# Reordering the pieces of an encoder block's input projection

**Trace summary.** One profiled execution on the slowest core, in us unless ns is written; L12 is line 12 of the kernel. 1 busy time (PEld: TensorE's weight loads), 2 busy tenths in 40 slices (PEclk: granted clock), 3 DMA queues, 4 the chain that ended last, 5 costly groups with the idle time before them and its releaser, 6 DMA issues.

```text
span 190.3 us, 2742 instructions; the slowest of 8 cores (188.2 to 190.3 us)
## 1 busy us (share of the span) xinstructions
PE 179.3 (94%) x984; PEld 147.5 (78%) x984; DVE 157.2 (83%) x211; ACT 147.1 (77%) x224; POOL 5.3 (3%) x10
## 2 busy tenths in 40 slices
PE   7899799999977999999999999999999999999980
PEld 7899568788846667788878888888888888888880
DVE  0479984789679999998999999999959998599522
ACT  3599746969378889999689999998799777996112
POOL 0000005000000000000000000000000000000030
PEclk9999999999999999999999999999999999999996
DMA  5999999999999999829999999999999999980003
GB/s 151 230 297 293 322 303 327 315 305 317 300 346 332 305 295 308 294 63 228 305 345 332 314 319 330 333 354 326 276 343 334 343 318 360 313 344 17 3 0 110
DMA packets 16158, 52.56 MB, mean 276 GB/s; under 512 B 1680, under 2 KB 2064, under 8 KB 16144
## 3 DMA queue, kind: packets, MB, share of 16 engines
q1 hardware_dynamic: 16000, 52.12, 86.1%
q10 hardware_dynamic: 144, 0.26, 0.4%
HBM read 51.85 MB, written 0.52 MB: 275 GB/s over the span
## 4 chain that ended last, share of the span: by engine, by line
PE 58%; DMA 14%; DVE 13%; ACT 7%; SPq 3%; issue 3%; ACTq 0%
PE ps L538 18%; PE ps L540 17%; PE ps L539 17%; DMA w_raw<-w_out 10%; DMA w_raw<-xkv 4%; DVE w_lo L1096 3%; DVE w_lo L1093 3%; ACT x_hi L892 2%; SPq L510 2%; PE ps L806 2%; ACT x_sq L886 1%; DVE negmax L1216 1%; ACT w_hi L877 1%; DVE x_sq L1107 1%; DVE turned L1236 1%
## 5 line engine op out<-in xcount | busy, mean ns | idle before, releaser
L1096 DVE TENSOR_TENSOR w_lo<-w_raw,w_hi 128x1024 fp32r<-128x1024 f32 (+1 forms) x58 | 62.6, 1108 | 5.7 <-ACT w_hi L877 4.9
L877 ACT CAST w_hi<-w_raw 128x1024 fp32r<-128x1024 f32 (+1 forms) x58 | 54.5, 966 | 11.8 <-DMA w_raw<-w_in 7.7
L1096 DVE TENSOR_TENSOR late_lo<-late_raw,w_hi 128x1024 fp32r<-128x1024 f32 x24 | 27.9, 1218 | 4.2 <-ACT w_hi L877 4.0
L538 PE MATMUL ps<-w_hi,uT_hi 128*128 128x512 f32 (+1 forms) x72 | 26.7, 371 | 0.0
L540 PE MATMUL ps<-w_hi,uT_lo 128*128 128x512 f32 (+1 forms) x72 | 26.4, 367 | 0.0
L877 ACT CAST w_hi<-late_raw 128x1024 fp32r<-128x1024 f32 x24 | 24.2, 1057 | 2.4 <-PE ps L540 2.4
L538 PE MATMUL ps<-w_hi,x1T_hi 128*128 128x512 f32 x64 | 25.2, 394 | 0.0
L540 PE MATMUL ps<-w_hi,x1T_lo 128*128 128x512 f32 x64 | 25.0, 390 | 0.0
L539 PE MATMUL ps<-w_lo,x1T_hi 128*128 128x512 f32 x42 | 16.3, 389 | 0.0
L539 PE MATMUL ps<-late_lo,uT_hi 128*128 128x512 f32 (+1 forms) x44 | 15.9, 362 | 0.0
L540 PEld LDWEIGHTS ps<-w_hi,uT_lo 128*128 128x128 f32 x72 | 13.5, 188 | 2.4
(11 more groups left out here) (154 smaller groups left out, 333.2 us busy)
## 6 DMA issues: line engine op xcount, KB each, us to landing
w_raw<-w_up SPq DMA_DIRECT2D x21, 512.0 KB, 18.8
late_raw<-w_down SPq DMA_DIRECT2D x19, 512.0 KB, 15.1
w_raw<-w_in SPq DMA_DIRECT2D x16, 512.0 KB, 16.4
w_raw<-w_down SPq DMA_DIRECT2D x13, 512.0 KB, 17.1
w_raw<-w_out SPq DMA_DIRECT2D x8, 512.0 KB, 19.8
w_raw<-xkv SPq DMA_DIRECT2D x8, 384.5 KB, 8.6
early_raw<-w_up SPq DMA_DIRECT2D x6, 512.0 KB, 13.9
late_raw<-w_up SPq DMA_DIRECT2D x5, 512.0 KB, 10.5
```

The lines of the kernel that those rows point to most:

```text
L538: nc.tensor.matmul(out, a_hi, b_hi, start=first, stop=False, skip_group_check=shared)
L877: ins = nc.scalar.copy(hi(n), raw(n))
L1096: ins = nc.vector.tensor_tensor(lo(n), raw(n), hi(n).bitcast(F32), ALU.subtract)
```

**Starting point.**

| what | value |
|---|---|
| time, median of 3 runs | 192.47 us (192.44 to 194.08) |
| profiled execution, its own time | 192.09 us |
| its span (slowest core, core 4) | 190.3 us |
| TensorE busy | 179.3 us (94%) |
| VectorE busy | 157.2 us (83%) |
| ScalarE busy | 147.1 us (77%) |
| DMA | 52.56 MB, mean 276 GB/s |
| 28 to 48 us: TensorE, VectorE, ScalarE busy | 19.92, 14.59, 15.73 of 20 us |
| 56 to 65 us: TensorE, VectorE, ScalarE busy | 6.71, 8.88, 6.90 of 9 us |
| 65 to 75 us: TensorE, VectorE, ScalarE busy | 10.00, 9.98, 9.13 of 10 us |

**Reference program.**

```python
h = rms_norm(x, norm_attn_g)
proj = h @ w_in                     # 1024 -> qa 512 | ka 128 | va 128 | qb 512 | kb 512 | vb 512
qa = rope_2d_axial(rms_norm(qa, q_norm_g), s)
ka = rope_2d_axial(rms_norm(ka, k_norm_g), s)
ya = global_gqa_attention(qa, ka, va)                        # group A
yb = neighbourhood_attention(qb, kb, vb, nat_rel_bias, rows) # group B
y = jnp.concatenate([rms_norm(ya, out_norm_a_g), rms_norm(yb, out_norm_b_g)], axis=-1)
x = x + y @ w_out
u = jnp.square(jax.nn.relu(rms_norm(x, norm_mlp_g) @ w_up))
return rms_norm(x + u @ w_down, final_norm_g)
```

**Modification.** The pieces of w_in get a new order: the first piece of B's values (two of its eight row blocks) is loaded and used behind the fourth tile of x; A's query pieces alternate with B's query and key pieces, and A's last query piece is used behind B's last. The three other value pieces follow. TensorE makes the high passes of both halves of a query or value piece before their low passes. A's keys are scaled, squared and normed while the projection runs; A's queries are normed by themselves, later. On ScalarE the third and fourth value pieces are cast behind the turned queries and keys of B, the roots for A's queries and the load of the exponential's table. On VectorE A's queries are scaled ahead of the first row maxima and rotated behind them. A's keys are turned before its queries. The gain of x comes in a DMA of its own rather than as a last column of each row of x. One PSUM bank changes its user.

```diff
+KV_PIECE = [0, 1, 2, 3, 5, 6, 7, 8]
+V_PIECE = [4, 21, 22, 23]
+QK_PIECE = [9, 10, 11, 12, 14, 16, 18, 19]
+QA_PIECE = [13, 15, 17, 20]
+OUT = 2 * DT + 2 * QA_PIECES
...
-QB_BANK, KB_BANKS, STAT_BANK, VB_BANKS = 5, (3, 4), 6, (6, 7)
+QB_BANK, KB_BANKS, VB_BANKS = 5, (3, 4), (6, 7)
+STAT_BANK, WARM_BANK = QA_BANK, VB_BANKS[0]
...
-            for n in range(IN_KV, IN_QA):
-                load_piece(n)
-            for n in range(IN_QA, IN_QK):
-                load_piece(n)
-            for n in range(IN_QK, IN_QK + 4):
+            for n in range(0, QA_PIECE[3]):
                 load_piece(n)
             sp.dma_start(tables[:, :], tables_c).then_inc(tables_landed, 16)
-            for n in range(IN_QK + 4, IN_V):
-                load_piece(n)
+            load_piece(QA_PIECE[3])
             sp.dma_start(ident[:, :], ident_c).then_inc(ident_landed, 16)
-            load_piece(IN_V)
-            load_piece(IN_V + 1)
+            load_piece(V_PIECE[1])
...
             sp.wait_ge(x_ms_ready, 1)
+            load_piece(V_PIECE[2])
             load_bias(0)
-            load_piece(IN_V + 2)
+            load_piece(V_PIECE[3])
             load_bias(1)
-            load_piece(IN_V + 3)
...
+            for k in range(4):
+                project_x(k)
+            first_values()
+            for k in range(4, DT):
+                project_x(k)
+            for k in range(3):
+                project_qk(k)
+            mean_squares_x()
+            project_qk(3)
+            pe.wait_ge(x_rms_ready, 1)
+            for i in range(3):
+                project_qa(i)
+                project_qk(4 + i)
+            project_qk(7)
+            project_qa(3)
...
-            values_in(0)
-            values_in(1)
+            values_in(2)
             pe.wait_ge(ident_landed, 16)
             pe.wait_ge(qkb_ready, 3)
             turn(PREP_QB, lambda j: qkb[:, 0, j * P:(j + 1) * P])
             for prep in (PREP_KB0, PREP_KB1):
                 turn(prep, lambda j: qkb[:, 1 + j % 2, (2 * (prep - PREP_KB0) + j // 2) * P:
                                          (2 * (prep - PREP_KB0) + j // 2 + 1) * P])
-            values_in(2)
             values_in(3)
+            values_in(4)
             pe.wait_ge(prep_lo, PREP_KB0 + 1)
             scores(0)
-            values_in(4)
+            values_in(5)
             scores(1)
-            values_in(5)
+            values_in(6)
             pe.wait_ge(prep_lo, PREP_KB1 + 1)
             pe.wait_ge(max_ready, 2)
             scores(2)
             turn_probs(0)
-            values_in(6)
+            values_in(7)
             pe.wait_ge(max_ready, 4)
+            pe.wait_ge(keys_turned, 1)
+            turn(PREP_KA, lambda j: pj_kv[:, j * KV:j * KV + KVH * HD])
             pe.wait_ge(queries_turned, 1)
             turn(PREP_QA, lambda j: pj_q[:, j * P:(j + 1) * P])
-            pe.wait_ge(keys_turned, 1)
-            turn(PREP_KA, lambda j: pj_kv[:, j * KV:j * KV + KVH * HD])
             turn_probs(1)
-            values_in(7)
 
             pe.wait_ge(max_ready, 6)
             scores(3)
-            pe.wait_ge(prep_lo, PREP_KA + 1)
+            turn_probs(2)
+            pe.wait_ge(prep_lo, PREP_QA + 1)
             scores(4)
-            turn_probs(2)
             values_b(0)
             pe.wait_ge(max_ready, 8)
             scores(5)
...
+            act.dma_start(norm_gain[:, :], norm_gain_in).then_inc(norm_gain_landed, 16)
...
+            def scale_kv(t):
                 nc.scalar.mul(pj_kv[:, t * KV:(t + 1) * KV], ps[KVA_BANKS[t // 2]][:, t % 2 * KV:(t % 2 + 1) * KV],
                               rstd[:, t:t + 1]).then_inc(pj_ready, 1)
-            split(IN_QK + 3)
+
+            act.wait_ge(rstd_ready, 1)
+            scale_kv(0)
+            scale_kv(1)
+            split(14)
+            scale_kv(2)
+            scale_kv(3)
+            split(15)
+            act.wait_ge(pj_ready, TILES)
+            nc.scalar.activation(rt[:, 0, AH * HD:].rearrange("p (t h d) -> p t h d", h=KVH, d=HD), key_part(pj_kv),
+                                 ACT.Square).then_inc(head_sq_ready, 1)
+            splits(16, 18)
+
+            act.wait_ge(hss_ready, 1)
+            nc.scalar.activation(hrms[:, AH:], hss[:, AH:], ACT.Sqrt, bias=eps[:, 0:1], scale=1.0 / HD).then_inc(
+                hrms_ready, 1)
+            splits(18, 22)
+
+            act.wait_ge(w_used, QK_PIECE[-1] + 1)
+            for i, (bank, t) in enumerate(((QB_BANK, 0), (KB_BANKS[0], 0), (KB_BANKS[1], 1))):
+                nc.scalar.mul(qkb[:, i, :], ps[bank][:, :], rstd[:, t:t + 1]).then_inc(qkb_ready, 1)
+            act.wait_ge(w_used, QA_PIECE[-1] + 1)
+            nc.scalar.mul(pj_q, ps[QA_BANK][:, :], rstd[:, 0:1]).then_inc(pj_ready, 1)
             act.wait_ge(pj_ready, 1 + TILES)
             nc.scalar.activation(rt[:, 0, 0:AH * HD], pj_q, ACT.Square).then_inc(head_sq_ready, 1)
-            nc.scalar.activation(rt[:, 0, AH * HD:].rearrange("p (t h d) -> p t h d", h=KVH, d=HD), key_part(pj_kv),
-                                 ACT.Square).then_inc(head_sq_ready, 1)
-            split(IN_QK + 4)
-
-            act.wait_ge(hss_ready, 1)
-            nc.scalar.activation(hrms[:, :], hss[:, :], ACT.Sqrt, bias=eps[:, 0:1], scale=1.0 / HD).then_inc(
-                hrms_ready, 1)
-            splits(IN_QK + 5, IN_QK + 6)
-            splits(IN_QK + 6, IN_V + 2)
-            nc.scalar.activation(table_load[:, 1:2], eps[:, :], ACT.Exp)
-
-            act.wait_ge(w_used, IN_V)
-            for i, (bank, t) in enumerate(((QB_BANK, 0), (KB_BANKS[0], 0), (KB_BANKS[1], 1))):
-                nc.scalar.mul(qkb[:, i, :], ps[bank][:, :], rstd[:, t:t + 1]).then_inc(qkb_ready, 1)
 
             def prep_high(prep, dst):
                 act.wait_ge(prep_turned, prep + 1)
@@ -934,12 +971,14 @@
                     ins = nc.scalar.copy(dst, src)
                 ins.then_inc(prep_hi, 1)
 
-            split(IN_V + 2)
             prep_high(PREP_QB, qbT_hi[:, :, :].rearrange("p j q -> p (j q)"))
             for i, prep in enumerate((PREP_KB0, PREP_KB1)):
                 prep_high(prep, kbT_hi[:, 2 * i:2 * i + 2, :].rearrange("p j k -> p (j k)"))
-                if i == 0:
-                    split(IN_V + 3)
+            act.wait_ge(hss_ready, 2)
+            nc.scalar.activation(hrms[:, 0:AH], hss[:, 0:AH], ACT.Sqrt, bias=eps[:, 0:1], scale=1.0 / HD).then_inc(
+                hrms_ready, 1)
+            nc.scalar.activation(table_load[:, 1:2], eps[:, :], ACT.Exp)
+            splits(V_PIECE[2], OUT)
...
-            scale_heads()
-            split(IN_V + 1)
+            sum_keys()
+            splits(17, 19)
+            scale_keys()
+            splits(19, 21)
             rotate_keys()
-            split(IN_V + 2)
+            split(V_PIECE[1])
             add_key_parts()
...
+            sum_queries()
             prep_low(PREP_QB, flat(qbT_lo[:, :, :]), flat(qbT_hi[:, :, :]))
             for i, prep in enumerate((PREP_KB0, PREP_KB1)):
                 prep_low(prep, flat(kbT_lo[:, 2 * i:2 * i + 2, :]), flat(kbT_hi[:, 2 * i:2 * i + 2, :]))
-            split(IN_V + 3)
-            rotate_queries()
-            add_query_parts()
+            split(V_PIECE[2])
+            scale_queries()
...
             row_maxes(0)
+            split(V_PIECE[3])
+            rotate_queries()
+            add_query_parts()
             row_maxes(1)
             row_maxes(2)
             split(OUT)
+            prep_low(PREP_KA, kT_lo[:, :], kT_hi[:, :])
+            prep_low(PREP_QA, flat(qT_lo[:, :, :]), flat(qT_hi[:, :, :]))
             split(OUT + 1)
-            prep_low(PREP_QA, flat(qT_lo[:, :, :]), flat(qT_hi[:, :, :]))
-            prep_low(PREP_KA, kT_lo[:, :], kT_hi[:, :])
             keep_turned(1)
```

More of the change, by code:

```diff
@@ L57 @@
 CHUNKS = FF // D
-X_ROW = SEQ + KV + 1
+X_ROW = SEQ + KV
 X_PITCH = 832
-IN_KV = 0
-IN_QA = IN_KV + DT
 QA_PIECES = DT // 2
[L63 to L66, removed]
+KV_PIECE = [0, 1, 2, 3, 5, 6, 7, 8]
[3 more added lines that the diff above has]
+OUT = 2 * DT + 2 * QA_PIECES
 UP = [OUT + DT + o * DT for o in (0, 1, 3, 5)]
@@ L128 @@
 LAST = ((0, BANK, 6), (BANK, BANK // 2, 7), (BANK + BANK // 2, BANK // 2, 2))
-PREP_QB, PREP_KB0, PREP_KB1, PREP_QA, PREP_KA = range(5)
+PREP_QB, PREP_KB0, PREP_KB1, PREP_KA, PREP_QA = range(5)
 PREP_BANK = (QB_BANK, *KB_BANKS, *S_BANKS[1])
@@ L188, in tables_layout, with x_rows_layout @@
     return np.concatenate([rope, np.broadcast_to(qk_gains, (P, qk_gains.shape[1])), row_gains], 1)
-def x_rows_layout(tokens, w_in, gain):
+def x_rows_layout(tokens, w_in):
     rows = np.zeros((D, X_PITCH), np.float32)
-    rows[:, :X_ROW] = np.concatenate([tokens.T, w_in[:, QA_COLS:A_COLS], gain[:, None]], 1)
+    rows[:, :X_ROW] = np.concatenate([tokens.T, w_in[:, QA_COLS:A_COLS]], 1)
     return rows
@@ L209, in bias_layout, with encoder_program @@
     return out.reshape(P, BH * WIN)
-def encoder_program(nc, xkv_in, x_in, w_in, bias_c, final_gain, w_out, w_up, w_down, tables_c,
```

(133 more changed lines are left out.)

**Estimate beforehand.** The prediction took VectorE's chain behind B's keys as the bound from 53.6 us until the attention ends. Maxima 0.6 us later plus part of 1 us, some 0.8 us carried through the dense MLP, gave 193.2 us, range 190.2 to 195.2.

**After the run.** The edit cost 3.7% of the run time.

The changed kernel is slower: 198.58 us against 192.44 us for the kernel before, medians of all five runs of each. A second measurement on another chip gave 197.68 against 190.09 us, a ratio of 1.040 (1.037 to 1.042).

What follows compares the result with a forecast made beforehand.

Steps and rivals of the forecast that it cites:

- the query phase would lose about 2 us of TensorE's waits: Query phase: an early value piece and alternating heavy and light pieces remove about 2 us of TensorE waits.
- B's last keys would no longer stand behind the last value piece: ScalarE before B's turns: the late last value piece no longer holds B's last keys; VectorE's 2.49 us wait goes.
- B's turns would stay near 48.5 us: End of B's keys: turns stay near 48.5 us, the second value piece's low part coming behind A's key rotation.
- the third value piece's low part would be ready near 53 us: After B's turns: three casts, a root, the 1.28 us load, cast and subtraction put this low part near 53 us.
- the first scores would come near 55 us and the first maxima 2.4 us earlier than before: Attention start: scores near 55 us instead of 52; first maxima, ahead of A's query rotation, about 2.4 us earlier.
- the sum: Whole forecast: 0.6 us plus part of 1 us, some 0.8 us later, carried through the dense MLP.
- the 60.2 us forecast: Attention: last value piece and rotation between first and second maxima move the latter's end from 59.6 to about 60.2 us.
- VectorE's chain sets the time behind B's keys: From 53.6 us to the attention's end: VectorE is packed, so its chain gives the change's worth, some 0.8 us later.
- The forecast's row of TensorE waiting for VectorE: Kernel before, after about 45 us: profile row in which TensorE waits 2.29 us for the first row maxima.
- A's turned keys would keep VectorE waiting up to a microsecond: Attention, after the maxima: A's turned keys keep VectorE waiting up to another microsecond.
- a delay is carried in full through the dense MLP: After the attention: the delay of some 0.8 us carries through the dense MLP, giving 193.2 us.
- Its strongest way to the other side: Second value piece split sooner, early 2 us survive B's turns: about 190.4 us; chance of over 1% faster 0.25.

**Why the prediction was wrong.**

The main cause of the slowdown is one place in ScalarE's order. The third piece of B's values is cast behind B's turned queries and keys, a root and a table load of 1.28 us. Its low part comes near 54 us, and TensorE, which had no other work allowed ahead of it, stood idle for 3.30 us on every core and then ran at half clock for a while. With that piece alone cast and subtracted earlier, the kernel took 1.0105 times the time before instead of 1.0395: 2.9% of 190 us, or 5.5 of the 7.5 us lost. With idle matmuls filling the same wait, so that the clock stayed full, it took 1.0285: about 2 us of the 5.5 us are the clock, the rest is the wait. The last 2 us are two places in VectorE's order, put back together and not apart: the second value piece subtracted behind the rotation of A's keys (TensorE idle 0.6 to 1.35 us), and A's turned keys and queries handled ahead of the second piece of the output product (VectorE idle 1.06 us, then TensorE 1.6 us). With all three put back the time was that of the kernel before, 0.9994.

Step by step:

- The prediction held that the query phase would lose about 2 us of TensorE's waits. That was right in kind: these waits, 1.1 us on the slowest core and 1.7 us on core 0, are gone. But TensorE came to the second value piece before its low part was there, and waited up to 1.35 us for it.
- It held that B's last keys would no longer stand behind the last value piece, so that VectorE's wait of 2.49 us for them would fall away. Right: on the slowest core the low parts of B's turned queries and keys follow each other without a gap from 49.22 us. Waits of 1.72 us for the third value piece's cast and 3.12 us for the first scores stand there in its place.
- It held that B's turns would stay near 48.5 us, because the second value piece's low part comes behind the rotation of A's keys. Right: they ran from 47.95 us on the slowest core, and the next product started at 49.18 us.
- It held that the third value piece's low part would be ready near 53 us. About a microsecond off: on the slowest core TensorE got it at 54.1 us, after a wait of 3.29 us.
- It held that the first scores would come near 55 us and the first maxima 2.4 us earlier than before. This step failed on a term that the sum did not have: it went on at full pace behind the wait, while TensorE fell to half clock (0.89 of full from 45 to 60 us on seven cores, 0.78 on the slowest). On the slowest core six matmuls took 2.9 us instead of 1.4, and the scores began at 57.0 us. The first maxima came at 58.0 us, 0.6 us later than before, and the three pairs ended near 64.0 us instead of the 60.2 us forecast.
- It held that VectorE's chain sets the time behind B's keys, and so that only 0.6 us and part of another would be lost. TensorE's idle time before the third value piece's low part, which follows from the forecast's own times, was priced at nothing. This is the step that failed most: that wait took 3.30 us on every core. The forecast's row of TensorE waiting for VectorE, 2.29 us for the first maxima, was read from the slowest core, core 4; on six of eight cores of the kernel before TensorE had no wait over 0.3 us from 26 to 78 us. There TensorE itself was the bound, and its new gaps were lost in full: on core 0 its waits grew from 1.9 to 6.6 us, the half clock took about 1.4 us (against the same core with the wait filled), and the first product behind the attention started at 85.4 us instead of 79.3 us. Putting the rotation back ahead of the first maxima, which should have helped if VectorE's chain were the bound, gave 1.0404 times the time before, no gain.
- It held that A's turned keys would keep VectorE waiting up to a microsecond. Right, 1.06 us on the slowest core; what it did not follow is that TensorE then waits 1.58 us for the values that VectorE scales next.
- It held that a delay is carried in full through the dense MLP. Right: on the slowest core the first product behind the attention came 6.3 us later (87.05 against 80.72 us) and the span was 6.5 us longer.
- Its strongest way to the other side, the second value piece split sooner so that the early gain survives, was not what the kernel did. When that was made so, together with the two other places, B's turns started 1.4 us earlier on core 0, but the time was the same as before and not 2 us less.

**What to carry to other kernels.**

Where TensorE is gapless, count every new gap in it in full, and look at all cores before taking a wait of the slowest one as the kernel's. When pieces are reordered, walk each engine's fixed order up to the moment at which the next engine needs the piece: work put ahead of a cast (here three copies out of PSUM, a root and a table load) is paid by whoever waits for the cast, although the same cast would have fitted into 1.7 us of idle time just before. And price a gap in TensorE with the slow matmuls that may follow it, by rows that show them.

**What the runs showed of the hardware.**

Behind a wait of 3.30 us the granted clock fell on every core of the changed kernel, to 0.89 over 15 us on seven of them and 0.78 on one, and that cost about 2 us on top of the wait. From the first product of the second value piece to the first product behind the attention, core 0 took 37.1 us with the wait filled by idle matmuls and 38.5 us without them; core 4, where the clock was lower for longer, took 40.6 us. Even this wait did not always lower the clock: with only the rotation of A's queries put back, one of the eight cores kept 1.00 from 45 to 60 us behind a wait of 3.29 us, and three showed 0.77. A wait of 1.6 us lowered it on some cores only: with the root and the table load moved back, all eight cores kept 1.00 from 45 to 60 us through a wait of 1.6 us in the projection, but cores 1 and 7 of that same run showed 0.91 from 60 to 80 us, where TensorE waits 1.57 or 1.58 us in the attention, and six showed 1.00. What tells these cores apart was not found. In the changed kernel core 4 alone has both the 0.78 and such a second drop, and it has the longest span of the eight cores, 196.8 us; in a second profile of the same kernel two cores have both, and again the two longest spans, 196.1 and 195.9 us.
